# A two-layer hybrid model step: transposes of the state space branch, its first scaling, the keys' rotation and three attention score units take other places in the order

### Which function is being tuned?

```python
def ssd(x, dt, a, bm, cm, h0):                 # state space branch, chunks of 128 tokens
    ...
    acum = jnp.cumsum(dt * a, axis=2)
    xdt = x * dt[..., None]                    # "first scaling"
    lmat = jnp.exp(jnp.where(tri, diff, -jnp.inf))
    scores = jnp.einsum('bcihn,bcjhn->bcijh', cm, bm) * lmat
    y_diag = jnp.einsum('bcijh,bcjhp->bcihp', scores, xdt)
    chunk_states = jnp.einsum('bcjhn,bcjh,bcjhp->bchpn', bm, decay_end, xdt)
    h_final, h_starts = lax.scan(step, h0, ...)     # the chain over chunks
    y_off = jnp.einsum('bcihn,bchpn->bcihp', cm, h_starts) * jnp.exp(acum)[..., None]
    ...

def long_conv(u, hf, hb, bias):                # hyena branch, called twice
    spec = jnp.fft.rfft(uf, n=2 * L, axis=1) * jnp.fft.rfft(k, axis=0)[None]
    y = jnp.fft.irfft(spec, n=2 * L, axis=1)[:, :L]
    ...

def attend(q, k, v, mask, sink):               # attention branch, 128-token blocks
    s = jnp.einsum('bqkgd,bskd->bkgqs', q, k) * (HEAD_DIM ** -0.5)
    ...
    e = jnp.exp(s - m)
    prob = e / (jnp.sum(e, axis=-1, keepdims=True) + jnp.exp(sk - m))
    return jnp.einsum('bkgqs,bskd->bqkgd', prob, v)

q = apply_rope(q, cos, sin)                    # the rotation, for the sample's tokens
k = apply_rope(k, cos, sin)
```

### Which lines change?

TensorE's transposes to token order wait for the fifth SiLU instead of the sixth, and the fourth and fifth of them take the slots of the first and second; the wait for the sixth stands ahead of the first chunk's scores. The scaling of the first chunk's inputs (two halves) moves from before the chain into its steps 3 and 5. In the attention branch, the keys' rotation comes after the inverse's first tile and score units 0, 1 and 2 after its second, third and fourth, with VectorE's maxima and first scalings between its work on these tiles; the score tiles and the statistics change places in memory, GpSimd's sink columns wait for an earlier event, and ScalarE takes the second unit's exponential ahead of its copies.

```diff
-    S_sb = [arena[:, 12032 + 2 * S_W * i:12032 + 2 * S_W * (i + 1)].rearrange("p (g n) -> p g n", g=2) for i in range(3)]
+    S_sb = [arena[:, 7680 + 2 * S_W * i:7680 + 2 * S_W * (i + 1)].rearrange("p (g n) -> p g n", g=2) for i in range(3)]
...
-    stat = arena[:, 9344:9344 + 120].rearrange("p (n c) -> p n c", c=6)
+    stat = arena[:, 12032:12032 + 120].rearrange("p (n c) -> p n c", c=6)
...
@@ TensorE @@
-                pe.wait_ge(scalar_done, Sc["xbc", 5])
+                pe.wait_ge(scalar_done, Sc["xbc", 4])
                 for c in range(NT):
-                    s = take(pe, "V", "x_tok", c)
+                    s = take(pe, "V", "x_tok", c, reuse=(l, "x_tok", c - 3) if c >= 3 else None)
...
+                pe.wait_ge(scalar_done, Sc["xbc", 5])
                 scores_of(0)
...
                     Tn(m.then_inc(tensor_done, 1), "hyY", o)
-
-                scores(0)
-                turned_pairs(4)
-                scores(1)
+                    if o == 0:
+                        turned_pairs(4)
+                    else:
+                        scores(o - 1)
+
...
-                for n in range(len(UNITS) + 3):
+                for n in range(2, len(UNITS) + 3):
...
-                    if 2 <= n < len(UNITS):
+                    if 3 <= n < len(UNITS):
                         scores(n)
@@ VectorE @@
-                    for r in range(2):
-                        if c >= 2:
-                            dve.wait_ge(tensor_done, Tn["y", c - 2])
-                        Vc(dve.tensor_tensor(heads(xdt[c % 2][r]), heads(x_tok[:, c, :]), dt_of(c, r), ALU.mult)
-                           .then_inc(vector_done, 1))
+
+                def scaled_inputs(c, r):
+                    if c >= 2:
+                        dve.wait_ge(tensor_done, Tn["y", c - 2])
+                    Vc(dve.tensor_tensor(heads(xdt[c % 2][r]), heads(x_tok[:, c, :]), dt_of(c, r), ALU.mult)
+                       .then_inc(vector_done, 1))
...
                     if i + 1 < len(CHAIN):
                         weighted(i + 1)
+                    if i in (3, 5):
+                        scaled_inputs(0, i // 4)
                     dve.wait_ge(tensor_done, Tn["state", c, r])
...
                     masked_scores(c)
+                    for r in range(2):
+                        scaled_inputs(c, r)
                     decayed_scores(c)
...
+                ROPES = (0, 4, 1, 2, 3)
+
...
-                    if o >= 2:
-                        dve.wait_ge(vector_done, Vc["rope", o - 2])
-                    Vc(dve.tensor_tensor(rot_tmp[o % 2], slot(used("rot", o))[:, 0:512], K("sin"), ALU.mult)
+                    at = ROPES.index(o)
+                    if at >= 2:
+                        dve.wait_ge(vector_done, Vc["rope", ROPES[at - 2]])
+                    Vc(dve.tensor_tensor(rot_tmp[at % 2], slot(used("rot", o))[:, 0:512], K("sin"), ALU.mult)
...
-                softmax_max(0)
-                rope(4)
-                softmax_max(1)
-                softmax_scale(0)
-                for n in range(2, len(UNITS) + 3):
+                dve.wait_ge(vector_done, Vc["Y", 1, 1])
+                for o in range(4):
+                    rope(o)
+                    dve.wait_ge(tensor_done, Tn["hyY", o])
...
+                    if o == 0:
+                        rope(4)
+                    else:
+                        softmax_max(o - 1)
+                    if o >= 2:
+                        softmax_scale(o - 2)
+                for n in range(3, len(UNITS) + 3):
@@ ScalarE @@
                 exps(0)
+                exps(1)
...
-                for n in range(1, len(UNITS) + 2):
+                for n in range(2, len(UNITS) + 2):
@@ GpSimd @@
-                        pool.wait_ge(vector_done, Vc["hyY", 3])
+                        pool.wait_ge(vector_done, Vc["Y", 1, 1])
```

More of the change, by code:

```diff
@@ L1846, in rope @@
                     dve.wait_ge(vector_done, Vc.count)
[L1847 to L1858, removed]
+                    Vc(dve.tensor_tensor(x, x, rot_tmp[at % 2], ALU.add).then_inc(vector_done, 1), "rope", o)
                 def sink_of(n, g):
@@ L1889, in attended @@
                     Vc(dve.tensor_copy(attY[:, t, b * P:(b + 1) * P], slot(used("att", n))[:, 0:P]).then_inc(vector_done, 1), "att", n)
-                softmax_max(0)
-                rope(4)
-                softmax_max(1)
-                softmax_scale(0)
-                for n in range(2, len(UNITS) + 3):
+                dve.wait_ge(vector_done, Vc["Y", 1, 1])
+                for o in range(4):
+                    rope(o)
+                    dve.wait_ge(tensor_done, Tn["hyY", o])
+                    got = token_tiles(used("hyY", o))
+                    Vc(dve.tensor_tensor(hyY[:, o, 0:LP], x2T[:, o, 0:LP], got[:, 0:LP], ALU.mult).then_inc(vector_done, 1))
+                    by_parity = lambda t: t[:, o, LP:T].rearrange("p (n two parity) -> p parity two n", two=2, parity=2)
+                    Vc(dve.tensor_tensor(by_parity(hyY), by_parity(x2T),
+                                         got[:, LP:T].rearrange("p (parity two n) -> p parity two n", parity=2, two=2), ALU.mult)
+                       .then_inc(vector_done, 1), "hyY", o)
+                    if o == 0:
[5 more added lines that the diff above has]
+                for n in range(3, len(UNITS) + 3):
                     if n < len(UNITS):
```

### Where does the old version spend its time?

One profiled execution on the slowest core, in us unless ns is written; L12 is line 12 of the kernel. 1 busy time (PEld: TensorE's weight loads), 2 busy tenths in 40 slices (PEclk: granted clock), 3 DMA queues, 4 the chain that ended last, 5 costly groups with the idle time before them and its releaser, 6 DMA issues.

```text
span 2588.4 us, 39112 instructions
## 1 busy us (share of the span) xinstructions
PE 2517.3 (97%) x17091; PEld 2283.8 (88%) x17091; DVE 1214.8 (47%) x1853; ACT 832.5 (32%) x1232; POOL 187.1 (7%) x158
## 2 busy tenths in 40 slices
PE   6989999999999999999999999999999999999998
PEld 5948867899998999999988687769999989999997
DVE  3587788423235312323367878873323352222325
ACT  5433223512226322121364332253222452212222
POOL 0031110001110000000001301100011100000000
PEclk9999999999999999999999999999999999999999
DMA  7332111133332232323214321013332312222221
GB/s 256 108 109 69 41 35 68 58 123 115 104 100 82 82 102 94 102 94 102 82 41 137 81 86 28 28 68 98 116 106 82 113 59 68 87 66 82 66 82 41
DMA packets 215200, 223.88 MB, mean 86 GB/s; under 512 B 29544, under 2 KB 205104, under 8 KB 214134
## 3 DMA queue, kind: packets, MB, share of 16 engines
q1 hardware_dynamic: 215030, 221.38, 27.3%
HBM read 212.71 MB, written 8.65 MB: 86 GB/s over the span
## 4 chain that ended last, share of the span: by engine, by line
PE 87%; DVE 6%; ACT 2%; DMA 1%; issue 1%; SPq 1%; POOL 0%; DVEq 0%; ACTq 0%
PE ps L668 65%; PE ps L651 4%; PE ps L639 3%; PE ps L1190 3%; PE ps L718 2%; DVE arena L1735 1%; PE ps L909 1%; PE ps L1367 1%; PE ps L1095 1%; DVE arena L1872 1%; PE ps L1169 1%; DMA weights<-in_w_in_dram 1%; PE ps L1145 1%; PE ps L1333 1%; PE ps L1332 1%
## 5 line engine op out<-in xcount | busy, mean ns | idle before, releaser
L668 PE MATMUL ps<-arena_parts,weights_parts 128*128 128x320 f32 x8768 | 1513.0, 310 | 1.5 <-DVE arena L1558 1.5
L668 PEld LDWEIGHTS ps<-arena_parts,weights_parts 128*128 128x128 f32 x8768 | 1339.5, 188 | 24.0 <-DVE modulation L1456 6.6
L548 DVE TENSOR_TENSOR weights_parts<-weights,weights_parts 128x2048 fp32r<-128x2048 f32 (+2 forms) x134 | 269.9, 2014 | 759.4 <-ACT weights_parts L540 759.3
L668 PE MATMUL ps<-normed_parts,weights_parts 128*128 128x320 f32 x2528 | 575.5, 309 | 0.0
L668 PEld LDWEIGHTS ps<-normed_parts,weights_parts 128*128 128x128 f32 x2528 | 424.6, 188 | 0.0
L540 ACT CAST weights_parts<-weights 128x2048 fp32r<-128x2048 f32 (+2 forms) x134 | 224.3, 1674 | 256.1 <-PE ps L668 146.4
L639 PE MATMUL ps<-arena_parts,weights_parts 128*128 128x320 f32 x768 | 123.2, 315 | 1.9 <-DVE arena_parts L1974 1.9
L639 PEld LDWEIGHTS ps<-arena_parts,weights_parts 128*128 128x128 f32 x768 | 114.7, 188 | 6.4 <-DVE arena_parts L1974 2.9
L1987 DVE TENSOR_TENSOR act<-arena,ps 128x640 f32<-128x640 f32 x40 | 32.9, 821 | 174.5 <-PE ps L668 174.5
L651 PE MATMUL ps<-arena_parts 128*128 128x320 f32 x448 | 95.5, 319 | 14.3 <-DVE arena_parts L803 10.1
L2346 ACT CAST arena_parts<-act 128x640 fp32r<-128x640 f32 x44 | 31.8, 727 | 238.0 <-DVE act L1987 236.7
(11 more groups left out here) (282 smaller groups left out, 2586.1 us busy)
## 6 DMA issues: line engine op xcount, KB each, us to landing
weights<-in_w_in_dram SPq DMA_DIRECT2D x48, 1024.0 KB, 5.4
weights<-in_ada_w_dram SPq DMA_DIRECT2D x40, 1024.0 KB, 6.4
weights<-in_ffn_w_gate_dram SPq DMA_DIRECT2D x22, 1024.0 KB, 5.4
weights<-in_ffn_w_up_dram SPq DMA_DIRECT2D x22, 1024.0 KB, 5.4
weights<-in_ffn_w_down_dram SPq DMA_DIRECT2D x24, 768.0 KB, 4.3
weights<-in_w_out_dram SPq DMA_DIRECT2D x8, 1024.0 KB, 5.0
residual_dram<-residual SPq DMA_DIRECT2D x2, 2560.0 KB, 12.1
residual<-residual_dram SPq DMA_DIRECT2D x2, 2560.0 KB, 9.3
```

Source lines behind the costliest of these rows:

```text
L548: Vc(dve.tensor_tensor(part_view(m, 1), raw_view(n), part_view(m, 0).bitcast(F32), ALU.subtract) .then_inc(vector_done, 1), "part", m)
L668: m = pe.matmul(tokens(s)[0:cols, lo:hi], a[:, k, oc], x[k][:, lo:hi], start=k == 0 and i == 0, stop=k == n - 1 and i == 2)
```

### How fast was the old version?

| what | value |
|---|---|
| median of three runs | 2593.48 us |
| the profiled execution's own time | 2590.26 us |
| its span | 2588.4 us |
| TensorE busy | 2517.3 us (97%) |
| VectorE busy | 1214.8 us (47%) |
| ScalarE busy | 832.5 us (32%) |
| GpSimd busy | 187.1 us (7%) |
| chain of waits | TensorE 87%, VectorE 6%, ScalarE 2%, DMA 1%, issue 1% |
| granted TensorE clock over the span | 0.992 |

### What was predicted before the run?

The prediction took TensorE to bound the kernel (97% busy). State space 3.7 us plus attention 1.0 us per layer, times two layers, gave 9.4 us, shaded to 8.5: 2585.0 us, range 2581.0 to 2590.0.

### Faster or slower?

Change in run time: -0.59%.

| what | before | after |
|---|---|---|
| median time, first measurement | 2593.45 us | 2577.73 us |
| ratio, with its 95% interval | | 0.9941 [0.9927, 0.9955] |
| the same, measured once more later | 2592.82 us | 2576.44 us, 0.9936 [0.9919, 0.9953] |
| the profiled execution's own time | 2590.26 us | 2576.74 us |
| its span | 2588.4 us | 2575.0 us |

A forecast was written before the change was run, and what follows sets the result against it.

The forecast's parts named there:

- TensorE is the engine whose time the span is, and the change acts where it idles: Whole kernel: TensorE 97% busy, the chain of waits 87% its own; the change acts where it idles, twice per layer.
- The transposes' earlier start: State space stage: waiting for five SiLUs starts the first tile some 2.5 us earlier; about 1.5 us counted per layer.
- Moving the first scaling: State space stage, per layer: 4.3 us saved, less 1.3 in the chain and 2.0 for stretched weightings, plus about 1.2 overlap.
- The chain's modulation load: Inside the state space chain: a 5.77 us load, started by the second block's rows, moves up with them instead of blocking.
- The attention's start: Second inverse to first values, 6.7 us with little work: only 1.0 us gained per layer, as values still follow the third unit.
- the inverse's end: Attention branch: the keys' rotation and two score units move before the second inverse's end and delay it by 1.7 us.
- Total 9.4 us, shaded to 8.5: Whole kernel: 4.7 us per layer over two layers gives 9.4 us, shaded to 8.5, for 2585.0 us.

### Why was the prediction right in its mechanism and wrong in its size?

The main cause of the measured 15.7 us has two parts: waits of TensorE that went, worth 8.5 us where executions before and after have the same mean clock, and TensorE's clock, which stays at its higher level through stages where those waits stood, worth the rest, some 6 to 8 us. The forecast had the first part, 9.4 us summed and shaded to 8.5, and nothing of the second.

The two profiled executions, 13.4 us apart, split in much the same way, as far as single traces can show it. The state space stretch took 265.30 us in a layer that had the old order and a fall of the clock behind the transposes only (the attention's new order alone, second layer), and 262.64 us with the whole change and the same fall: 2.7 us of waits per layer. The attention stretch took 104.74 us at full clock in the old order and 103.43 in the new: 1.3 us. Twice their sum is 7.9 us of waits; the other 5.4 of the stretches' 13.3 us are the clock.

*TensorE is the engine whose time the span is, and the change acts where it idles.* Right. The two stretches around the changed stages hold 13.3 of the 13.4 us between the spans of the two profiled executions.

*The transposes' earlier start is worth 1.5 us per layer.* About right: 1.9 us with them alone, in the layer where the clock fell in the same places as before. That kernel's time (ratio 0.9997) didn't show it, because its executions ran at a lower mean clock (median 0.9895 against 0.991); at one clock it was 2.3 us faster, 1.2 per layer. Why its clock was lower stays open.

*Moving the first scaling is worth some 2.2 us: 4.3 us go, 1.3 come back in the chain of chunk states, 2.0 go to weightings stretched by GpSimd, and overlap returns 1.2.* The picture was right, the size too large. Two weightings took 2.25 and 2.06 us instead of 0.68, which gives back 2.95 us and not 2.0, and the moved scalings took 0.68 each (the forecast's 0.60 was the share of one in the chain of waits). The chain's modulation load moved up by 4.6 us, and TensorE's waits for such loads stayed as they were (2.6 us before, 2.7 after, both layers together). With the scaling moved alone, the stretch lost 2.9 us per layer; 1.3 of them are waits, and 1.6 are a fall of the clock behind the 2.2 us wait in the chain, which went with the wait. At one clock that kernel was 3.5 us faster, 1.7 per layer.

*The attention's start is worth 1.0 us per layer.* Right for the waits: 1.3 us at full clock, with the inverse's end 2.1 us later (1.7 forecast) and the first values 1.3 us earlier.

*Total 9.4 us, shaded to 8.5.* This is the step that failed: it added waits and took the matmuls' own durations for fixed. TensorE's busy time fell by 6.5 us for the same 17091 matmuls. In the old attention order the same instructions took 104.73 us where the granted clock was full, 106.51 where it fell at the start (0.57 from 1699 to 1707 us of the trace before), and 107.23 where the stretch's mean was 0.95. Each trace has two layers. With the new attention order, six of six traced layers stayed at full clock (103.42 to 103.44 us); with the old one and nothing filled in, six of eight did not. In the chain, none of eight traced layers with the scaling moved lost the clock, against five of eight without. That the waits alone, 8.5 us at one clock, meet the shaded forecast so closely is partly luck: the scaling was put too high, by the traces the other two terms a little too low, and the shading had no reason beside it.

The profiled execution before also understates the matter: its mean clock was 0.992, while the median of 42 executions was 0.991, with one down to 0.986 (2597.38 us). The page's line of the clock in 40 slices shows 9 throughout, and a fall of a few us in a slice of 65 doesn't show in it; windows of a few us do.

The Trainium skill's page "TensorE: Matmul & The Clock Gate", section "HAM oscillation — how this bites in real kernels", says that waits between groups of matmuls can put the engine back to its lower clock, so that the next group starts slow. The traces agree, with a reservation: behind a wait of 2.21 us, 16 small matmuls took 1.94 us, behind one of 2.11 us in another execution they took 1.07.

Still open: whether filling the idle time alone would keep the clock. Two matmuls of 384 columns put into the attention's idle time, with the order unchanged, changed the time by no more than its uncertainty (0.9995 [0.9985, 1.0006]); the attention's two traced layers kept their clock and took 104.75 and 104.74 us, but falls in the state space stage remained. Nor is it separated which move within the attention part (the rotation, the score units, the exponential) is worth how much, or why the clock falls in one execution behind a wait and not in the next.

### What carries over to other kernels?

A wait of TensorE in a stage of many short steps can be worth more than its length: in this kernel the clock fell behind such waits in 19 of 24 traced places, and where a wait had gone (in the chain of chunk states and in the attention) in none of 14. So look at the granted clock in windows of a few us around each wait, and put the price of a fall, read from a layer or an execution that had none, into the sum. Where two engines get in each other's way, ask which operation the disturbance falls on next: here it moved from two scalings that stood ahead of a wait to two weightings in the chain, and was still cheaper. When executions of one kernel differ by 10 us, compare them at one mean clock before a change is judged.

### What was not expected of the hardware?

The same program's executions spread from 2587.00 to 2598.38 us, and their mean granted clock, 0.994 to 0.986, goes with them almost in order: 1.44 us for each 0.001. The falls follow TensorE's waits (1.1 to 2.6 us in these traces), but not in each execution, and one of them (with the transposes alone moved, in the second layer's chain) lasted for 11 us at a mean of 0.53, though TensorE was busy all that time.
